# Normed context rows transposed by DMA and modulated from SBUF, in place of TensorE transposes and PSUM evictions

## What was changed

The context rows xb[16] and xb[17] are no longer transposed on TensorE. Two transposing DMA transfers on SyncE's queue write them to a new SBUF tile hcx, which lies where the first modulation weights (wm0) were. VectorE modulates all 8 feature tiles from hcx into hcT; ScalarE's half of that work is gone. VectorE scales the two context tiles before the rotation of the last key block instead of after it. SyncE issues the two transposes ahead of those of key block 3, and the loads of wm10 and wm11 wait for them. The two halves of the last value block follow one another on TensorE with nothing between.

```diff
     wm = [m.take(f"wm{i}", [128, 2, 8, 128], BF16) for i in range(4)] + wm
+    hcx = Cursor(nc, tb_at).take("hcx", [128, 8, NCTX], BF16)
     m = Cursor(nc, ya_at + 8192)
...
...
 
-    hx_dve = {0: (0, 2, 4, 6), 2: (4, 5), 3: (0, 1, 4, 5), 4: (0, 1, 4, 5)}
+    hx_dve = {0: (0, 2, 4, 6), 2: (4, 5), 3: (0, 1, 4, 5), 4: tuple(range(8))}
     vhalves = [(h, b, j) for h, b in hb for j in range(2)]
...
...
     d_rope = ev("d_rope", [0], 16)
+    d_hcx = ev("d_hcx", [0], 32)
     d_kn = [ev(f"d_kn{b}", heads, 32) for b in blocks]
...
...
     xtk_done = ev("xtk_done", range(8))
-    xtr_done = ev("xtr_done", [(b, p) for b in (2, 3, 4) for p in range(2)])
+    xtr_done = ev("xtr_done", [(b, p) for b in (2, 3) for p in range(2)])
     rope_set = ev("rope_set", blocks)
...
...
 
-        return (4 if b == 2 or kt < 4 else 6) + kt % 4 // 2, (kt % 2) * (512 if b < 4 else 256)
+        return (4 if b == 2 or kt < 4 else 6) + kt % 4 // 2, (kt % 2) * 512
 
...
...
             pe.wait_ge(hxd_done.sem, hxd_done[b, on_dve[-1]])
-        pe.wait_ge(hxa_done.sem, hxa_done[b, 4 * p + 3])
+        if b < 4:
+            pe.wait_ge(hxa_done.sem, hxa_done[b, 4 * p + 3])
 
...
 
-        rows = range(4 * b, 4 * b + 4) if b < 4 else range(16, 18)
+        rows = range(4 * b, 4 * b + 4)
         if p == 0:
...
...
             pe_hx(pe, 2, 1)
-        elif b == 3:
+        else:
             pe.wait_ge(rope_mul.sem, rope_mul[0, 1, "q", 1])
-        else:
-            pe_hx(pe, 3, p)
         for kt in range(4 * p, 4 * p + 4):
...
...
         pe_pair0(pe, 3, "q")
-        pe_v0(pe, 3, [0])
-        pe_xtr(pe, 4, 0)
-        pe_xtr(pe, 4, 1)
-        pe_v0(pe, 3, [1])
+        pe_v0(pe, 3)
         pe_ctx0(pe, 0)
...
...
         act.wait_ge(xtr_done.sem, xtr_done[b, p])
-        w = 0 if b < 4 else 1
+        w = 0
         for kt in range(4 * p, 4 * p + 4):
...
             bank, at = xtr_bank(b, kt)
-            if b < 4:
-                dst, src = hxT[:, kt, b * 512:(b + 1) * 512], psb(bank)[:, at:at + 512]
-            else:
-                dst, src = hcT[:, kt, :], psb(bank)[:, at:at + 256]
+            dst, src = hxT[:, kt, b * 512:(b + 1) * 512], psb(bank)[:, at:at + 512]
             act.activation(out=dst, in_=src, func=AF.Identity, scale=acol[:, w, kt:kt + 1],
...
...
         act_v(act, 0, 3, 0)
-        act_hx(act, 4, 0)
-        act_hx(act, 4, 1)
         act_v(act, 0, 3, 1)
...
...
 
-        dve.wait_ge(xtr_done.sem, xtr_done[b, p])
+        if b < 4:
+            dve.wait_ge(xtr_done.sem, xtr_done[b, p])
+        else:
+            dve.wait_ge(d_hcx.sem, d_hcx[0])
         w = 0 if b < 4 else 1
...
                 continue
-            bank, at = xtr_bank(b, kt)
+            bank, at = xtr_bank(b, kt) if b < 4 else (0, 0)
             if b < 4:
...
             else:
-                dst, src = hcT[:, kt, :], psb(bank)[:, at:at + 256]
+                dst, src = hcT[:, kt, :], hcx[:, kt, :]
             dve.tensor_scalar(out=dst, in0=src, scalar1=acol[:, w, kt:kt + 1], scalar2=bcol[:, w, kt:kt + 1],
...
...
         dve_masks2(dve)
-        dve_rope(dve, 0, 3, "k")
         for t in range(16, 18):
             dve_xb(dve, t)
+        dve_rope(dve, 0, 3, "k")
         dve_rope(dve, 0, 3, "q")
...
...
         elif j >= 10:
-            pool.wait_ge(xtr_done.sem, xtr_done[4, 1])
+            pool.wait_ge(d_hcx.sem, d_hcx[0])
         pool.dma_start(out=wm[j][:], in_=wm_d[j]).then_inc(d_wm[j].sem, 16)
...
...
             sp_x(sp, t)
-        for b in blocks:
+        for b in range(3):
             sp_ktr(sp, 0, b)
+        sp.wait_ge(xb_done.sem, xb_done[17])
+        for j in range(2):
+            sp.dma_start_transpose(out=hcx[:, :, j * 128:(j + 1) * 128], in_=xb[j][:]).then_inc(d_hcx.sem, 16)
+        sp_ktr(sp, 0, 3)
 
```

## The computation

```python
hx = rms_norm(x, norm_g[l]) * (1.0 + sc_x) + sh_x          # x   (8, 2048, 1024)
hc = rms_norm(ctx, norm_g[l]) * (1.0 + sc_c) + sh_c        # ctx (8, 256, 1024)
kv_c = hc @ w_in[l][:, RET_QK:2 * RET_QK + RET_V]          # context keys and values
s_f, s_b = context_states(kc_h, vc_h, lg_f, lg_b)          # two start states per head
px = split_columns(hx @ w_in[l])                           # q, k, v, z_a, u, v_g, z_b, g_a, g_b
q, k = axial_rope(q), axial_rope(k)                        # the rotation of the grid tokens
# forward and backward retention per head (4 heads) from s_f and s_b, group norm, silu(z_a);
# spatial-gating MLP; sigmoid-gated sum of both; w_out; x + gt_x * out; final rms_norm
```

## The kernel as it stood

| | |
|---|---|
| time, median of 3 runs | 824.17 us |
| span of the profiled execution (slowest core) | 821.1 us |
| spans of the 8 cores | 819.4 to 821.1 us |
| TensorE matmul busy | 775.0 us (94%) |
| VectorE busy | 440.3 us (54%) |
| ScalarE busy | 411.8 us (50%) |
| GpSimd busy | 325.8 us (40%) |
| chain that ended last, share on TensorE | 86% |
| mean granted TensorE clock, 8 cores | 0.997 to 0.999 |

### Profiler output for the unedited kernel

One profiled execution on the slowest core, in us unless ns is written; L12 is line 12 of the kernel. 1 busy time (PEld: TensorE's weight loads), 2 busy tenths in 40 slices (PEclk: granted clock), 3 DMA queues, 4 the chain that ended last, 5 costly groups with the idle time before them and its releaser, 6 DMA issues.

```text
span 821.1 us, 14863 instructions; the slowest of 8 cores (819.4 to 821.1 us)
## 1 busy us (share of the span) xinstructions
PE 775.0 (94%) x4640; PEld 422.9 (52%) x4640; DVE 440.3 (54%) x747; ACT 411.8 (50%) x886; POOL 325.8 (40%) x415
## 2 busy tenths in 40 slices
PE   0488999999999999999999999999999999999996
PEld 0246656665766667655544445544444444444443
DVE  2248667777887779654524659951111111111676
ACT  6497576667768766876536652321111111111444
POOL 5025527743762567166522367524243412211000
PEclk9999999999999999999999999999999999999999
DMA  8999671234225312651066041001334222210595
GB/s 224 173 247 170 99 117 39 34 57 86 41 40 83 60 28 52 117 103 27 14 130 153 1 75 29 1 26 45 85 83 95 66 40 51 52 52 1 203 299 216
DMA packets 50076, 72.13 MB, mean 88 GB/s; under 512 B 36560, under 2 KB 36688, under 8 KB 48592
## 3 DMA queue, kind: packets, MB, share of 16 engines
q0 software_dynamic: 5760, 29.62, 21.4%
q1 hardware_dynamic: 44096, 41.29, 18.6%
q10 hardware_dynamic: 144, 0.26, 0.1%
HBM read 84.00 MB, written 8.40 MB: 113 GB/s over the span
## 4 chain that ended last, share of the span: by engine, by line
PE 86%; DMA 5%; ACT 3%; DVE 2%; issue 2%; POOL 1%; SPq 0%; ACTq 0%; DVEq 0%; POOLq 0%
PE ps L356 59%; PE ps L526 10%; PE ps L667 7%; PE ps L569 5%; DMA sb_wm<-wm 4%; PE ps L633 2%; PE ps L586 1%; DMA sb_xs<-x 1%; PE ps L468 1%; ACT sb_junk L806 1%; PE ps L756 1%; POOL sb_wm L1464 1%; DVE sb_xb L1127 0%; ACT sb_Tb L888 0%; PE ps L417 0%
## 5 line engine op out<-in xcount | busy, mean ns | idle before, releaser
L1424 DVE TENSOR_TENSOR sb_sga<-ps,sb_sga 128x512 f32<-128x512 f32 x32 | 22.1, 692 | 178.0 <-ACT sb_sgb L1088 178.0
L356 PE MATMUL ps<-sb_hxT,sb_w4s 128*128 128x512 bf16 x512 | 115.7, 379 | 0.0
L1087 ACT ACTIVATE sb_sga<-ps 128x512 f32<-128x512 f32 x32 | 19.1, 597 | 179.2 <-PE ps L356 179.2
L1623 POOL TENSOR_TENSOR sb_mT<-sb_sga,sb_sgb 128x512 bf16<-128x512 f32 x32 | 40.5, 1266 | 158.0 <-DVE sb_sgb L1425 158.0
L526 PE MATMUL ps<-sb_hxT,sb_wh 128*128 128x512 bf16 x384 | 89.7, 379 | 0.0
L356 PEld LDWEIGHTS ps<-sb_hxT,sb_w4s 128*128 128x128 bf16 x512 | 50.1, 98 | 60.2
L1488 POOL TENSOR_TENSOR sb_qfb<-sb_q,sb_qdec 128x256 bf16<-128x256 bf16 x64 | 42.9, 671 | 80.4 <-DVE sb_kS L1218 59.2
L1474 POOL TENSOR_TENSOR sb_k<-sb_rtmp 128x512 bf16<-128x512 f32 x32 | 41.3, 1310 | 80.4 <-DVE sb_rtmp L1180 80.4
L569 PE MATMUL ps<-sb_hxT,sb_wh 128*128 128x512 bf16 x256 | 64.4, 379 | 0.0
L356 PE MATMUL ps<-sb_hxT,sb_wZ 128*128 128x512 bf16 x256 | 60.5, 379 | 0.3 <-ACT sb_szb L1078 0.3
L356 PE MATMUL ps<-sb_wh,sb_hxT 128*128 128x256 bf16 x512 | 60.8, 273 | 0.0
(11 more groups left out here) (164 smaller groups left out, 1424.8 us busy)
## 6 DMA issues: line engine op xcount, KB each, us to landing
sb_xs<-x SPq DMA_DIRECT2D x32, 512.0 KB, 8.9
sb_wh<-wh POOLq DMA_DIRECT2D x16, 512.0 KB, 10.1
sb_w4s<-w POOLq DMA_DIRECT2D x8, 1024.0 KB, 10.0
y<-sb_xs SPq DMA_DIRECT2D x15, 512.0 KB, 3.2
sb_wm<-wm POOLq DMA_DIRECT2D x12, 512.0 KB, 20.0
sb_wst<-wout SPq DMA_DIRECT2D x8, 512.0 KB, 7.8
sb_wU<-wB POOLq DMA_DIRECT2D x1, 2048.0 KB, 16.2
sb_wV<-wB POOLq DMA_DIRECT2D x1, 2048.0 KB, 15.8
```

The costliest lines, as they stand in the source:

```text
L356: last = pe.matmul(out, l, r, start=(i == 0), stop=(i == len(pairs) - 1))
L1623: pool.tensor_tensor(out=mT[:, dtile, tb * 512:(tb + 1) * 512], in0=sga[n % 2][:], in1=sgb[n % 2][:], op=ALU.add).then_inc(m_done.sem, 1)
```

## Timing with the edit

The edit hardly moved the run time (+0.33%).

The changed kernel takes 827.1 us (826.63 to 827.38 us, 4 runs), the kernel before beside it 824.5 us (median of 6); the ratio is 1.0033 with a 95% interval of 1.0020 to 1.0046. It is about 2.7 us slower. Runs of either kernel in which the cores of one die ran at a lower clock are left out of this.

A forecast was written before the change was run, and what follows sets the result against it. TensorE was taken to bound nearly everywhere, VectorE's list ending last before the context matmuls. Savings, landing and modulations put their start near 96.0 us, gaining 0 to 0.6 us: 824.0 us predicted, range 822.7 to 826.8 us.

The forecast's parts named there:

- What bounds the stretch: End of the opening stage: VectorE's list ends last, context matmuls start at 96.0 us, and any shift passes to the end.
- The order of VectorE's list: Before the last value block: scaling first ends key rotation 1.7 us later; value matmuls start near 91.4 us, end near 95.2 us.
- The landing: Context transposes, issued at 89.0 and 90.3 us: weight loads fill the DMA engines to about 92 us, second lands at 94.5 us.
- The eight modulations: VectorE, after the transposes land: about 1.3 us for eight of 256 columns, from 0.5 us per 1024-column bf16 tile.
- The way to slower that the forecast named: Context transposes landing in 8.1 us behind full queues: context matmuls at 99.6 us, time 827.8 us.
- The sum that put the context matmuls near 96.0 us: Start of the context matmuls: near 96.0 us, at best 95.4 us when TensorE is ready, a gain of 0 to 0.6 us.

## Review

### Why the prediction was wrong

The measured 827.1 us lies above the forecast of 824.0 us with its range of 822.7 to 826.8 us, and the kernel became 0.33% slower where no change was the likeliest case.

The main cause: the 32 context matmuls (the context's keys and values of head 0) wait for the modulated context, and with the DMA transposes this comes so late that TensorE idles 2.1 to 3.5 us ahead of them instead of 0.76 us. That starts them 1.4 us later in the mean of the cores, and on seven of eight cores the idle time is followed by a fall of TensorE's granted clock to its lower level, which stretches the 32 context matmuls from 3.65 us to 5.1 to 5.3 us. Together this is 2.8 us, and from the first matmuls of the retention behind it to the end both kernels take the same 717.0 to 717.3 us. By an estimate from these numbers, the late start alone would have made about 825.9 us (824.5 + 1.4), inside the forecast range; the clock carried the time out of it.

Points of time within the kernel are given below on the scale of the trace before the change: the two traces are laid on the transposes of the last token block, ahead of which no engine's list differs. The kernels told below that differ in one thing were timed beside the kernel before at 822.9 us, in other runs than those of 827.1 and 824.5 us, so their ratios are compared and not their times.

Point by point:

- *What bounds the stretch* (VectorE's list ends last, TensorE runs without gaps behind it, and a shift passes to the end): right. Both the 1.4 us of later start and the 1.4 us of slower matmuls reached the end whole.
- *The order of VectorE's list*: the scaling of the context rows ahead of the key rotation was said to delay the value matmuls from 90.3 to 91.4 us and to give that back through the transposes gone from TensorE, which would be ready at 95.2 us. Right in kind, and too slow by 0.4 to 0.5 us: they started at 91.0 us and TensorE was ready at 94.7 us. The two scalings had been priced from where they ran beside GpSimd's additions (0.86 and 1.75 us); away from them they take 0.75 us each. With this order alone, and TensorE still transposing, the kernel took 822.6 us (ratio 1.0000), and the context matmuls started 0.4 us earlier than before.
- *The landing*: forecast at 94.5 us, with the second transpose issued at 90.3 us. On the slowest core it was issued 0.4 us earlier than that, at 89.9 us, and still landed at 95.0 us, after 5.1 us instead of 4.2 us; on the worst core VectorE could start only at 95.9 us (on three cores it started earlier than 94.5 us). The cause named in the forecast, the weight loads under way at the same time, was the right one: with these loads issued after the landing, the transposes landed in 3.2 us on all cores instead of 3.7 to 5.9 us, and the kernel took 823.2 us (ratio 1.0009). The landing came 0.5 us later than forecast on the slowest core and 1.4 us at worst.
- *The eight modulations*: forecast at 1.3 us, from 0.5 us for a tile of 1,024 columns. Divided among four of 256 this gives 1.0 us for eight; the forecast does not say where its other 0.3 us come from. Measured 2.14 us where they ran alone, 0.26 us apart and 0.34 us each: an operation on a quarter of the columns took half the time and not a quarter. Where they started early enough to run beside GpSimd's additions they took 2.4 to 3.2 us, as one of the eight was held up beside such an addition, up to 1.30 us long. So an early landing alone did not keep the start: with the landing in 3.2 us the context matmuls were still 0.55 us later than before. This term was off by 0.8 to 1.9 us.
- *The clock*: the step that is missing. The forecast took the context matmuls to cost the same 3.65 us wherever they start, and so let idle time cost only its length. With eight needless matmuls put into the gap the start was 0.4 us earlier in the mean and still 1.05 us later than before the change, the clock stayed at 1.00, the context matmuls took 3.65 us on every core, and the kernel took 823.9 us (ratio 1.0014 instead of 1.0033). The clock was half of the loss, 1.4 of 2.8 us. That the clock gives way after idle time agrees with the Trainium skill, "TensorE: Matmul & The Clock Gate", section "What's actually happening": "the default state is throttled, and activity releases the throttle."
- *The way to slower that the forecast named* (a landing in 8.1 us, 827.8 us) came near the time by another road: no landing took that long. The measured time is that of a start 1.4 us late, with a clock that nobody had priced.

Two steps failed. The sum that put the context matmuls near 96.0 us, "and at best at 95.4 us", was too short: on the slowest core they started at 97.4 us, 0.6 us of it by the landing and the step from it to VectorE, 0.8 us by the modulations. And the cost of the idle time ahead of them in TensorE's clock was put at nothing: they then ran 1.67 us longer.

### What to carry to other kernels

A transpose moved off the busiest engine helps only if its result is no later: 1 us of TensorE's transposes was saved here, and TensorE then waited 2.1 to 3.5 us. Price a gap of the bounding engine at its length and, if it is new and in the microseconds, at the matmuls behind it running at half clock too; check the cores one by one, since one that keeps its clock can sit beside seven that lose it. Small operations are priced from rows of their own size, and an operation that moves from PSUM to SBUF is also checked against what GpSimd does in SBUF at that moment.

### What the runs showed of the hardware

- The granted clock after a gap on TensorE is not a matter of the gap's length alone. Ahead of the context matmuls, after 1.88 us of idle it stayed at 1.00 on all eight cores (weight loads moved), after 2.13 us it fell on two cores and stayed on a third, and after 2.7 to 3.5 us it fell on all five. But ahead of an earlier block's transposes, near 64 us, a gap of 1.96 us was followed by a fall (core 6 of the kernel before: 0.50 from 64 to 66 us, and the 32 matmuls of 256 columns took 5.29 us), and one of 2.96 us was not (core 0 of the changed kernel: 1.00 throughout, 3.66 us). So no gap length in these traces is a safe bound. Timelines of these two (start us, us, engine, line, operation, [idle before <- what ended it]):

```profile
63.11 1.12 PE L417 MATMUL ps<-sb_ident,sb_xb 128*128 128x128 bf16 x16 [1.96 <-DVE sb_xb L1127]
64.02 5.29 PE L356 MATMUL ps<-sb_wh,sb_hxT 128*128 128x256 bf16 x32
```

```profile
65.20 1.05 PE L418 MATMUL ps<-sb_ident,sb_xb 128*128 128x128 bf16 x16 [2.96 <-DVE sb_xb L1120]
66.09 3.66 PE L358 MATMUL ps<-sb_wh,sb_hxT 128*128 128x256 bf16 x32
```

- The fall can come behind the start of the matmuls: on a core with 2.13 us of idle time the stretch from 96 to 98 us, in which the matmuls began at 96.9 us, has a clock of 0.92, and the next one 0.50 (core 6 of the changed kernel; us, then busy us and instructions of TensorE's matmuls, its weight loads, VectorE, ScalarE and GpSimd, the granted clock, the DMA share, GB/s):

```profile
96.00:98.00 2.00, 1.08 (x9) 0.96 (x10) 1.57 (x6) 0.00 (x0) 0.00 (x0) 0.92 0.91 104
98.00:100.00 2.00, 2.00 (x11) 1.41 (x10) 0.00 (x0) 0.04 (x1) 0.00 (x0) 0.50 1.01 193
```

- A DMA transpose from SBUF to SBUF of 128 x 1024 bf16 lands in 3.2 us with the DMA engines free, and in 3.7 to 5.9 us with 2 loads of 512 KB, issued 5.3 us ahead of it on GpSimd's queue, still under way.
- One modulation of 256 columns takes 0.34 us from SBUF and 0.39 to 0.40 us from PSUM, so leaving PSUM saved little; from SBUF one of eight took up to 1.30 us beside an addition of GpSimd, and in the traces from PSUM none did. The scaling of 1,024 float columns into bf16 took 0.75 us with GpSimd idle, and 0.86 and 1.75 us beside its additions.
